# An eight-core transformer block: keys first and values last, weight buffers in dead token tiles, the last weight unit in plain fp32

### What does this kernel compute?

```python
h = rmsnorm(x)                                   # x: 512 tokens x 2048
q_a, k_a, v_a, q_b, k_b, v_b = split(h @ w_in)
o_a = swa_sink_attention(rope(q_a), rope(k_a), v_a, sinks)    # banded, 16 heads, 4 kv heads
o_b = stick_breaking_attention(q_b, k_b, v_b)                 # 16 heads of 64, all 512 keys
gates = sigmoid(h @ w_gate + b_gate)             # 2 x 2048
x = x + (gates[0] * (o_a @ w_branch_a) + gates[1] * (o_b @ w_branch_b)) @ w_out
x = x + cross_attention(rmsnorm(x), rmsnorm(mem), w_xq, w_xkv, w_xo)   # 4 heads, 256 memory rows
x = x + (silu(hf @ w_g) * (hf @ w_u)) @ w_down   # hf = rmsnorm(x), hidden width 5632
return rmsnorm(x)
# stick-breaking, per query t and key s < t, z = q.k / 8:
#   a[t, s] = exp(log_sigmoid(z) + sum over s < j < t of log_sigmoid(-z[t, j]));  o = a @ v
```

### What was edited?

The order of the stream, the places of its buffers, and some small steps are changed. The eight key units come first: four of them are now units of four k-tiles over half of the heads (so that they can be used as the tokens arrive), four are as before. Then come the value units, which write a tile v of half the heads at a time. Light units, now 60 with branch_a among them, go 1 behind each of the first four heavy units, 6 behind each of the next eight and 2 behind each of the last four. Keys are kept for all pairs and their scale goes into the scores. Thirteen raw buffers beside the seven lie in tiles that die one by one (mask and z, at, the k-tiles of h behind their last value unit, v, gates), and the fifth w_hi buffer is dropped. The memory rows come in four parts, and each part is used for both halves. The last unit of the stream is multiplied as it arrives, in fp32, without a split. The squares of the down blocks are summed by TensorE rather than by reductions of VectorE, and TensorE runs 15 small matmuls on ones before its first work.

```diff
-HEAVY = [("v", u) for u in range(8)] + [("k", p) for p in range(PAIRS)]
-FIRST_LIGHT = LIGHT[:UNITS_OF["kv_a"] + 12 * 4]
+HEAVY = [("k", u) for u in range(PAIRS)] + [("v", u) for u in range(8)]
+EARLY = NUMBER["branch_b", 0]
+FIRST_LIGHT = [unit for unit in LIGHT if NUMBER[unit[0]] < EARLY]
+LIGHTS = [1, 1, 1, 1, 6, 6, 6, 6, 6, 6, 6, 6, 2, 2, 2, 2]
...
-        if quarter == 3 or n >= UK and (n < 8 or quarter != AT_KEYS):
+        for _ in range(lights * (quarter + 1) // 4 - lights * quarter // 4):
...
-H_FREE = FIRST_LATE - 1
+H_FREE = TURN["v", 7]
...
-SLOTS, LATE_SLOTS = 4, 1
+SLOTS, LATE_SLOTS = 4, 0
...
 RAW_SLOTS = 7
-LATE_AT = [6, 6, 7, 6]
-RAW_LATE = [(FIRST_LATE + LATE_AT[0], "keys"), *((FIRST_LATE + at, H_FREE) for at in LATE_AT[1:])]
-RAW_LATE += [(TURN["mem", 7] + 8, end_of("x_q", 0)), (TURN["mem", 7] + 9, TURN["mem", 7])]
+ROOM = [(SB_AT[PAIRS - 1] + 2, "keys"), (SB_AT[PAIRS - 1] + 8, "sb_turn"), (TURN["v", 3] + 3, "values"),
+        (TURN["v", 4], TURN["v", 4]), (TURN["v", 4], TURN["v", 4]), (TURN["v", 5], TURN["v", 5]),
+        (TURN["v", 5], TURN["v", 5]), (TURN["v", 6], TURN["v", 6]), (end_of("x_out", 0), end_of("x_out", 0)),
+        (TURN["v", 7], TURN["v", 7]), (TURN["v", 7] + 2, "last values"), (TURN["v", 7] + 2, "last values"),
+        (end_of("x_out", 0), end_of("x_out", 0))]
...
+SB_STAGES = ("sb_scores", "sb_soft", "sb_sum", "sb_exp", "sb_turn")
+for half in range(2):
+    stage(TURN["v", UK * half + 3], "v_out", half)
+    for p in range(UK * half, UK * half + UK):
+        stage(TURN["v", UK * half + 3] + 1, "sb_values", p)
...
-                    tt(kb[n % 2][:], heavy_ps[:, n % 4, :], rstd[:], ALU.mult).then_inc(k_ready, 1)
+                    copy(kb[n][:], heavy_ps[:, n % 4, :]).then_inc(k_ready, 1)      # on ScalarE
...
-                    nc.vector.scalar_tensor_tensor(z[:], bank_of("sb_scores", n), HD ** -0.5, mask[:],
-                                                   ALU.mult, ALU.add).then_inc(drained[BANKS["sb_scores", n][0]], 1)
+                    link(nc.vector.scalar_tensor_tensor(z[:], bank_of("sb_scores", n), HD ** -0.5, rstd[:],
+                                                        ALU.mult, ALU.mult))
+                    tt(z[:], z[:], mask[:], ALU.add).then_inc(drained[BANKS["sb_scores", n][0]], 1)
...
+                if p < UK:
+                    k = UK * p + quarter
+                    pe.wait_ge(h_lo, k + 1)
+                    for b in range(UK):
+                        cols = slice(BW * quarter + P * b, BW * quarter + P * (b + 1))
+                        dst = heavy_ps[:, b, :]
+                        hi, lo = (part[:, cols] for part in whole("k", p))
+                        mm(dst, hi, h_high(k), start=k == 0, stop=False)
+                        mm(dst, hi, h_low(k), start=False, stop=False)
+                        last = mm(dst, lo, h_high(k), start=False, stop=k == KT - 1)
+                    return last
...
+                if ((kind, n), u) == LAST:
+                    i = STREAM.index(LAST)
+                    weights = raw[RAW_SLOT[ARRIVAL_OF["unit", i]]]
+                    for j in range(UK):
+                        pe.wait_ge(part_in[IN_PARTS.index(i)][j], 16)
+                        last = mm(dst, f(own_tile(kind, UK * u + j)), weights[:, BW * j:BW * (j + 1)], start=False, stop=j == UK - 1)
+                    return last
...
+            def sum_squares(n):
+                pe.wait_ge(tiles_squared, n + 1)
+                for b in range(NB):
+                    last = mm(heavy_ps[:, 0, 0:T], ones[:], sq_own[:, b, :], start=n == 0 and b == 0,
+                              stop=n == NB - 1 and b == NB - 1)
+                return last
...
-                    link(tt(sq_own[:], x[:, tiles_, :], x[:, tiles_, :], ALU.mult))
-                    by_token = sq_own[:].rearrange("p k t -> p t k")
...
-                        link(nc.vector.reduce_sum(red[:], by_token, AX.X))
-                        last = tt(sq_sums[:, 0, :], sq_sums[:, 0, :], red[:], ALU.add)
+                    tt(sq_own[:], x[:, tiles_, :], x[:, tiles_, :], ALU.mult).then_inc(tiles_squared, 1)
...
+            pe.wait_ge(const_ready, 1)
+            for _ in range(WARM_UP):
+                mm(after_ps[:, 0, 0:P], ones[:], ones[:], start=True, stop=True)
```

More of the change, by code:

```diff
@@ L71 @@
 NUMBER = {b: i for i, b in enumerate(BLOCKS)}
+HEAVY = [("k", u) for u in range(PAIRS)] + [("v", u) for u in range(8)]
+EARLY = NUMBER["branch_b", 0]
 LIGHT = [(b, u) for b in BLOCKS for u in range(UNITS_OF[b[0]])]
-HEAVY = [("v", u) for u in range(8)] + [("k", p) for p in range(PAIRS)]
-FIRST_LIGHT = LIGHT[:UNITS_OF["kv_a"] + 12 * 4]
-AT_KEYS = 9
+FIRST_LIGHT = [unit for unit in LIGHT if NUMBER[unit[0]] < EARLY]
+LIGHTS = [1, 1, 1, 1, 6, 6, 6, 6, 6, 6, 6, 6, 2, 2, 2, 2]
+assert MEM_AT == sorted(MEM_AT) and sum(LIGHTS) <= len(FIRST_LIGHT)
 STREAM, PE_STEPS = [], []
 light = iter(FIRST_LIGHT)
-for n, heavy in enumerate(HEAVY):
+for heavy, lights in zip(HEAVY, LIGHTS):
     STREAM.append(heavy)
@@ L93 @@
 FIRST_LATE = len(STREAM)
[L94 to L99, removed]
+LATE_LIGHT = LIGHT[len(FIRST_LIGHT):]
+for a, b in ((("branch_b", 0), ("branch_b", 1)), (("out", 0), ("out", 1)), (("ffn_gate", 0), ("ffn_up", 0))):
+    LATE_LIGHT.remove((a, UNITS_OF[a[0]] - 1))
+    LATE_LIGHT.insert(LATE_LIGHT.index((b, UNITS_OF[b[0]] - 1)), (a, UNITS_OF[a[0]] - 1))
+for n, unit in enumerate(LATE_LIGHT):
+    STREAM.append(unit)
+    for m, at in enumerate(MEM_AT):
+        if at == n:
+            STREAM.append(("mem", MEM_ORDER[m]))
 PE_STEPS += [(unit, 0) for unit in STREAM[FIRST_LATE:]]
@@ L103 @@
 TURN = {unit: t for t, unit in enumerate(ENDED)}
-H_FREE = FIRST_LATE - 1
+H_FREE = TURN["v", 7]
+assert all(TURN[unit] < TURN["v", 4] for unit in FIRST_LIGHT if unit[0][0] != "branch_a")
 def end_of(kind, n):
@@ L141 @@
     RUN_BEFORE.append(max(at, RUN_BEFORE[-1] if RUN_BEFORE else 0))
[L145 to L149, removed]
+X_PARTS, MEM_PARTS, ROW_PARTS = 4, 4, 2
+MEM_BEFORE = [STREAM.index(("mem", 2 * m)) for m in range(MEM_PARTS)]
+MEM_ROWS_BEFORE = (STREAM.index(("v", 1)), STREAM.index(("v", 2)))
 ARRIVALS = []
 for i, unit in enumerate(STREAM):
-    if unit[0] == "v" and unit[1] < X_PARTS:
+    if unit[0] == "k" and unit[1] < X_PARTS:
         ARRIVALS.append(("x_in", unit[1]))
@@ L174, in free_at @@
     if kind == "x_in":
-        return TURN["v", i - 1] + 0.5 if i else -0.5
-    before = (MEM_BEFORE if kind == "mem_in" else MEM_ROWS_BEFORE)[i]
-    return TURN[STREAM[before - 3]] + 0.5
+        return TURN["k", i - 1] + 0.5 if i else -0.5
+    if kind == "mem_in":
+        return TURN["mem", 2 * i + 1]
+    return TURN[STREAM[MEM_ROWS_BEFORE[i] - 3]] + 0.5
 RAW_SLOT, RAW_BEFORE, RAW_USE = [], [], []
-last_in = [-1] * RAW_SLOTS
-used, in_parts = ([0] * (RAW_SLOTS + len(RAW_LATE)) for _ in range(2))
+free = [-1] * RAW_SLOTS + [turn for turn, _ in ROOM]
@@ L183 @@
+last_in = [None] * len(free)
+used = [0] * len(free)
 for n, arrival in enumerate(ARRIVALS):
-    last_in += [-1] * sum(arrival == ("unit", first) for first, _ in RAW_LATE)
-    free = [free_at(ARRIVALS[at]) if at >= 0 else -1 for at in last_in]
-    s = free.index(min(free))
+    there = [s for s in range(len(free)) if free_at(arrival) <= UNTIL.get(s, UNITS)]
+    s = min(there, key=lambda s: free[s])
     RAW_SLOT.append(s)
-    RAW_BEFORE.append(last_in[s] if used[s] else None)
-    used[s] += 1
@@ L190 @@
[L190 to L193, removed]
-STAGES = [[] for _ in range(UNITS)]
[L200 to L203, removed]
+    RAW_BEFORE.append(last_in[s])
@@ new lines @@
+    used[s] += not (arrival == ("x_in", 0) or arrival[0] == "unit" and arrival[1] in IN_PARTS)
+    RAW_USE.append(used[s])
+    last_in[s], free[s] = n, free_at(arrival)
+MEM_SLOT = [RAW_SLOT[ARRIVALS.index(("mem_in", m))] for m in range(MEM_PARTS)]
+MEM_SLOTS = set(MEM_SLOT)
+APART = ("out", "x_q")
+WARM_UP = 15
+STAGES = [[] for _ in range(UNITS)]
+MOVED = {("copy", 6): (0, 1, 0), ("copy", 29): (0, 2, 0), ("copy", 33): (0, 1, 0), ("norm", 0): (0, 1, 0),
+         ("norm", 1): (0, 1, -1), ("sb_scores", 4): (0, 0, -1), ("sb_scores", 6): (1, 0, -1),
+         ("sb_scores", 7): (0, 0, -1), ("sb_soft", 2): (1, 0, 0), ("sb_soft", 3): (1, 0, 0),
+         ("sb_soft", 5): (0, 1, 0), ("sb_soft", 6): (-1, 3, 0), ("sb_soft", 7): (0, -3, 0),
+         ("sb_sum", 0): (-1, 0, 0), ("sb_turn", 0): (-1, 0, 0), ("sb_turn", 7): (3, 0, 0),
+         ("sb_values", 0): (1, 0, 0), ("sb_values", 2): (2, 0, 0), ("sb_values", 4): (0, 0, -1),
+         ("sb_values", 5): (1, 0, -1), ("split", 19): (0, 3, 3), ("split", 21): (0, -1, 0),
+         ("split", 26): (0, 1, 0), ("split", 28): (0, 1, 1), ("split", 29): (3, 0, 0), ("stats", 0): (0, 0, -1),
+         ("swa_norm", 0): (0, 0, -1), ("swa_scores", 0): (-1, 0, 0), ("swa_values", 0): (0, 0, -1),
+         ("turn", 2): (0, 0, -1), ("turn", 4): (-2, 0, -7), ("turn", 5): (1, 0, -1), ("turn", 7): (1, 0, 0),
```

(135 more changed lines are left out.)

162 lines of the change are left out of this document (86 added, 76 removed).

### Where does the old version spend its time?

The page is one execution under the profiler, slowest core; times in us unless marked ns, Lnnn a source line. Parts: engine busy times, 40 slices in busy tenths (PEclk is TensorE's granted clock), DMA queues, the critical chain, the costliest instruction groups (busy, mean ns, idle before and its releaser), DMA issues.

```text
span 890.4 us, 8793 instructions; the slowest of 8 cores (879.0 to 890.4 us)
## 1 busy us (share of the span) xinstructions
PE 768.3 (86%) x3372; PEld 612.6 (69%) x3372; DVE 701.9 (79%) x534; ACT 595.3 (67%) x508; POOL 60.8 (7%) x62
## 2 busy tenths in 40 slices
PE   6989998999999988899988889887777877677766
PEld 5877887878888866788867667676555665555545
DVE  4986768768777868998775898987777787787777
ACT  6936665666666669886756778776666666666564
POOL 3620002000000000002110500000000000000000
PEclk9999999999999989999998889999999999999998
DMA  8966996788777789999999999999999999999992
GB/s 274 336 203 205 298 290 256 235 293 270 258 265 240 255 261 340 346 340 325 342 346 326 336 344 345 333 341 342 344 335 337 345 339 334 340 342 342 332 336 82
DMA packets 41802, 270.52 MB, mean 304 GB/s; under 512 B 4896, under 2 KB 5664, under 8 KB 10016
## 3 DMA queue, kind: packets, MB, share of 16 engines
q1 hardware_dynamic: 41472, 269.90, 90.3%
q10 hardware_dynamic: 288, 0.06, 0.0%
HBM read 269.42 MB, written 0.52 MB: 303 GB/s over the span
## 4 chain that ended last, share of the span: by engine, by line
PE 44%; DMA 27%; DVE 17%; ACT 8%; issue 3%; SPq 1%; POOL 0%; ACTq 0%; DVEq 0%; POOLq 0%
DMA raw<-w_stream 25%; DVE w_lo L880 12%; PE light_ps L1272 10%; PE light_ps L1273 10%; ACT w_hi L622 5%; PE heavy_ps L1201 3%; PE heavy_ps L1202 3%; PE heavy_ps L1203 3%; PE heavy_ps L1184 2%; PE heavy_ps L1186 2%; PE heavy_ps L1185 2%; PE after_ps L1294 2%; DMA raw<-x_t 2%; DVE h L1109 1%; PE heavy_ps L1217 1%
## 5 line engine op out<-in xcount | busy, mean ns | idle before, releaser
L880 DVE TENSOR_TENSOR w_lo<-raw,w_hi 128x2048 fp32r<-128x2048 f32 (+1 forms) x230 | 493.4, 2164 | 125.6 <-ACT w_hi L622 124.9
L622 ACT ACTIVATE w_hi<-raw 128x2048 fp32r<-128x2048 f32 (+1 forms) x230 | 404.1, 1776 | 142.9 <-PE light_ps L1273 73.0
L1272 PE MATMUL light_ps<-w_hi,act 128*128 128x512 f32 x328 | 139.6, 426 | 38.0 <-DVE w_lo L880 35.7
L1273 PE MATMUL light_ps<-w_lo,act 128*128 128x512 f32 x416 | 170.5, 410 | 0.0
L1272 PEld LDWEIGHTS light_ps<-w_hi,act 128*128 128x128 f32 x328 | 65.2, 199 | 62.7 <-DVE w_lo L880 49.6
L1273 PEld LDWEIGHTS light_ps<-w_lo,act 128*128 128x128 f32 x416 | 82.7, 199 | 15.8
L880 DVE TENSOR_TENSOR w_lo<-raw,late_hi 128x2048 fp32r<-128x2048 f32 (+1 forms) x39 | 83.0, 2134 | 11.3 <-ACT late_hi L622 11.1
L1272 PE MATMUL light_ps<-w_hi,hidden 128*128 128x512 f32 x140 | 60.2, 430 | 29.1 <-DVE w_lo L880 28.9
L622 ACT ACTIVATE late_hi<-raw 128x2048 fp32r<-128x2048 f32 (+1 forms) x39 | 69.4, 1780 | 13.5 <-DMA raw<-w_stream 13.0
L1273 PE MATMUL light_ps<-w_lo,h 128*128 128x512 f32 x192 | 74.8, 390 | 0.0
L1272 PE MATMUL light_ps<-w_hi,h 128*128 128x512 f32 x192 | 74.8, 389 | 0.0
(11 more groups left out here) (222 smaller groups left out, 984.9 us busy)
## 6 DMA issues: line engine op xcount, KB each, us to landing
raw<-w_stream SPq DMA_DIRECT2D x241, 1024.0 KB, 20.4
raw<-w_stream SPq DMA_DIRECT2D x28, 256.0 KB, 13.3
raw<-x_t SPq DMA_DIRECT2D x3, 1024.0 KB, 13.4
raw<-mem_rows SPq DMA_DIRECT2D x2, 1024.0 KB, 8.0
raw<-mem_t SPq DMA_DIRECT2D x2, 1024.0 KB, 18.4
raw<-x_t SPq DMA_DIRECT2D x4, 256.0 KB, 5.9
x<-x_own SPq DMA_DIRECT2D x1, 512.0 KB, 14.9
out_t<-t SPq DMA_DIRECT2D x4, 128.0 KB, 1.8
```

What stands on the lines that cost most here:

```text
L622: return nc.scalar.activation(dst, src, ACT.Copy, **kw)
L880: return nc.vector.tensor_tensor(dst, a, b, op)
L1272: mm(dst, tokens, hi, start=k == 0, stop=False)
L1273: last = mm(dst, tokens, lo, start=False, stop=k == end)
```

### How fast was the old version?

| what | before |
|---|---|
| time, median of 3 runs | 891.67 us |
| profiled execution, its own time | 892.25 us |
| its span, slowest core (all cores: 879.0 to 890.4) | 890.4 us |
| TensorE matmul busy | 768.3 us (86%), 3372 instructions |
| VectorE busy | 701.9 us (79%) |
| ScalarE busy | 595.3 us (67%) |
| read from HBM over the span | 269.42 MB, 303 GB/s |
| weight units: whole / in four parts | 241 / 28 parts |
| chain that ended last | PE 44%, DMA 27%, DVE 17%, ACT 8% |

### Faster or slower?

The kernel now needs 2.8% less time.

| | before | after |
|---|---|---|
| time, undisturbed runs | 888.08 to 893.02 us, median of 6 runs 891.36 | 863.11, 865.69, 865.76, 867.75 us |
| ratio, 95% interval | | 0.9715, 0.9686 to 0.9745 (faster) |
| span of core 6 | 890.4 us | 858.7 us |
| mean span, undisturbed cores | 883.8 us (8 cores) | 860.4 us (6 cores) |

The ratio makes 0.9715 x 891.36 = 866.0 us.

A forecast was written before the change was run, and what follows sets the result against it. The prediction took TensorE to set the pace up to about 330 us and the weight stream afterwards. From 892 us it took 36 us for stream read ahead and 3 us at the end: 853 us, range 838 to 868 us.

The forecast's parts named there:

- this cause: During TensorE's early work: the change hardly shortens that work but gives the stream room to read ahead.
- The stream held back until about 305 us, and unhindered only then: Early stage: stream need run unhindered only from about 305 us, when h's first k-tiles die; near 280 GB/s before.
- TensorE's early stage "hardly shorter", ending near 345 us: Value stage: first light units end at 329 us; eight branch_a units add 14 us and some afterwork, ending near 345 us.
- 36 us from 12 MB more read by 345 us: Stream at 345 us: 103 MB moved against about 91 MB before; twelve MB at 339 GB/s is 36 us.
- That need not be paid later: Stream after 345 us: the 36 us of stream read ahead need not be paid later.
- 3 us at the end: Kernel's end: reduction and sum of squares, 0.60 + 0.23 us, leave VectorE's chain; unsplit last unit and warm-up save 1 to 2 us.
- The feared side: Early and late: engines wait on each other in strict order, TensorE's early stage takes 40 us more, 898 us; slower 0.04.

### Why was the prediction right in its cause and range, and short of its centre?

**What made the kernel faster.** The kernel's early part is set by TensorE and its late part by the weight stream at 340 GB/s, so what counts is how far the stream has come when TensorE leaves keys and values. The change opens eight raw buffers in tiles that die while TensorE is still on the value units. With those eight opened only behind the last value unit, the kernel took 903.1 us, against 910.3 us for the kernel before and 882.8 us for the change with only its last unit treated otherwise, all on one chip; the change itself took 884.6 us, before 908.3 us, on another chip of like clock. So about 20 of 28 us come from the time at which these buffers open. TensorE's record up to 350 us was the same in both, 50.00 us busy of the last 50, and the stream moved 207 instead of 320 GB/s beside it. With three of the eight late the kernel took 4.9 us more than the change, with five 13.2 us, with all 19.5 us (lowest runs; 3.4, 16.7 and 18.5 us by the medians); the MB that the stream was short at 500 us price these at 6, 14 and 18 us. The prediction named this cause.

**The stream held back until about 305 us, and unhindered only then.** This step had the time wrong. By 300 us the stream was already 9.1 MB ahead of the old one (88.8 for 79.7 MB, mean of the cores), of 9.8 MB at 350 us. With the eight buffers opened late only 2.0 MB were short at 300 us, but 7.8 MB at 350 us. So the new order of the work brings the stream forward, and the buffers are what lets it stay there. What is left of the lead at 350 us without them is 9.8 - 7.8 = 2.0 MB, an estimate across chips. It would be worth 6 us, which fits the 7 us by which that kernel was still below the one before (13 us by the ratio of 0.9857, whose interval is wide). No run took the order, the keys' scaling and the warm-up apart.

**TensorE's early stage "hardly shorter", ending near 345 us.** It now ends at 335 to 340 us, where the old one reached the same place at 346 to 352 us. The prediction added 14 us to 329 us, for eight branch_a units, but the matmul at 329.17 us is that of the third branch_a unit; the first one starts at 319.58 us on the same core. From there the sum is 334 us, against 337.1 us measured. Most of the gain is idle time: on core 6 20.4 us of the first 352 us before, 9.4 us of the first 337 us after. Some 1.5 us of it are the 15 matmuls on ones ahead of the first work: TensorE's eighteenth real matmul starts at 12.4 us, before at 13.9 us.

**36 us from 12 MB more read by 345 us.** On core 6, whose rows the sum used, the amounts held: 103.2 MB against 91.4 MB at 345 us, and its span fell by 31.7 us. That the new one came out at 103 MB is partly luck, as the sum had 76 units used at 345 us and 16 more landed. The 76 were used at 337 us, and by then about 12 more had landed (100.4 MB, less some 8 MB of tokens, memory rows and masks, is 88 units). Core 6 was also the slowest core of before and 1.4 MB behind the mean of the cores. Over the undisturbed cores the lead at 350 us was 104.3 - 94.5 = 9.8 MB, 29 us, so this term was too large by 7 us: the sum took one core's lag for a property of the kernel.

**"That need not be paid later".** This step failed. Of 9.8 MB, 8.1 MB were left at 500 us (153.3 against 145.2 MB), so 5 us were given back. In 450 to 500 us TensorE works through the short serial steps around the cross-attention, and the stream, now far ahead, finds its buffers full: 303 GB/s in that window with all the lead, 341 to 343 GB/s with three, five or eight buffers opened late (core 0). In the repeated run of the change it is one gap of some 5 us near 480 us, at 51 GB/s, behind waits of 15.9 and 8.6 us of the stream's queue for the last memory unit and for the first unit behind the cross-attention. Taking 128 of 192 matmuls out of the memory units ahead of it left the dip (305 GB/s) and the time (884.1 us), so it is not TensorE's load there. The serial chain's own waits are the likely cause, but they were not shortened in a run, and a backlog in VectorE's splits is not excluded. The 8.1 MB are worth 24 us, which is the measured fall of the mean span, 883.8 to 860.4 us.

**3 us at the end.** None came. The reductions' 0.83 us became eight fp32 matmuls of 1.09 us together where two of 0.42 us together had been, which saves 0.2 us. The unsplit last unit costs: TensorE is behind the stream there and never waits for the split, and its plain fp32 matmuls take 3.45 us; split like the others they took 2.42 us. From the last weight matmul to the end core 6 takes 9.2 us before and after.

**The feared side.** The early stage did not lose 40 us to engines waiting in strict order; VectorE went from 73 to 90 us busy in 100 to 200 us and still kept TensorE busy 97 of 100.

So the mean span fell by 23.4 us and the time by 25.4 us, to 866 us; the rest is the spread of the cores (the slowest of the undisturbed ones was 6.6 us above their mean before and 3.6 us after, in the profiled runs). The forecast was 853 us, with a range of 838 to 868 us.

### What carries over to other kernels?

When one part of a kernel is set by an engine and a later one by the transfers, count what the stream has read when the first part ends: each buffer that opens earlier there is worth at most one transfer (1.049 MB, 3.1 us here; measured 1.6 to 2.6 us a buffer), since a serial stretch behind it can meet full buffers. So order the heavy work such that tiles die during it, and check the lead at the next serial stretch rather than at the hand-over. Take the sum over all cores, since the slowest one's lag is partly its own; and a step saved ahead of an engine that is behind anyway (the last unit's split) gains nothing, and here its replacement cost 1.0 us.

### What did the runs show of the hardware that was not expected?

The chips of the experiments granted TensorE a clock of 0.84 in the first 100 us and 0.86 in the next on most cores, while it was busy 97.60 and 99.67 us of 100; the chip of the first timing granted 0.98 in both stretches to the kernel before and 1.00 to the change (core 6). The change on the first of the two chips, two rows of core 0 and the first one of core 3 in the same execution:

```profile
0.00:100.00 100.00, 97.60 (x386) 81.49 (x387) 72.31 (x67) 64.10 (x67) 31.20 (x24) 0.84 0.83 254
100.00:200.00 100.00, 99.67 (x420) 81.80 (x420) 79.54 (x68) 63.54 (x58) 3.80 (x2) 0.86 0.89 268
...
0.00:100.00 100.00, 95.47 (x430) 78.56 (x431) 78.31 (x71) 67.79 (x69) 30.24 (x24) 1.00 0.87 278
```

In windows of 4 us core 0 has 0.81 in each one from 20 to 172 us and 1.00 in each from 176 to 220 us, with TensorE busy nearly all of both. That is a steady value between the levels of 1.2 and 2.4 GHz and not a mixture of them. Cores 2 and 3 were granted 1.00 throughout this time and ended at 856.7 and 862.6 us, the other six at 874.9 to 880.3 us: the lower clock costs 2%. It put the times up by as much, of before (908 us for 891) and after (885 for 866) alike, and left the ratio at 0.9724 beside 0.9715.
